# Triangle grams by blocks of 32 columns, gathered by two full-width ScalarE copies

### What does this kernel compute?

```python
def step(state, inp):
    r_t, w_t, k_t, v_t, kk_t, a_t = inp
    sa = jnp.einsum('bhvk,bhk->bhv', state, -kk_t)
    state = (state * w_t[:, :, None, :]
             + sa[..., None] * (kk_t * a_t)[:, :, None, :]
             + v_t[..., None] * k_t[:, :, None, :])
    return state, jnp.einsum('bhvk,bhk->bhv', state, r_t)
```

### Which lines change?

Each 64x64 gram is made in two blocks of 32 rows: the first 32 rows against all 64 columns, the last 32 rows against the last 32 columns, which are put where columns 0 to 31 of those rows were. So both diagonal blocks lie in columns 0 to 31. ScalarE gathers them with one copy of 128 partitions for each two pairs; VectorE's four copies for the second two pairs are gone, and its transpose waits for both ScalarE copies.

```diff
@@ ScalarE, tri_out(pp)
-                if pp == 0:
-                    for e in range(4):
-                        r = slice(e * SB, (e + 1) * SB)
-                        ins = nc.scalar.activation(tri_g[r, dst, :].rearrange("q (h n) t -> q h n t", h=2), src[r, :, :, e % 2 * SB:(e % 2 + 1) * SB], ACT.Copy)
-                    ins.then_inc(sem("tri_left"), 1)
-                else:
-                    after(sem("tri_right"), 4)
+                nc.scalar.activation(tri_g[:, dst, :].rearrange("q (h n) t -> q h n t", h=2), src[:, :, :, 0:SB], ACT.Copy).then_inc(sem("tri_left"), 1)
@@ VectorE
-            def tri_right():
-
-                after(sem("tri_mm"), PAIRS)
-                src = ps[:, 6:8, :].rearrange("q h (n t) -> q h n t", t=CH)
-                for e in range(4):
-                    r = slice(e * SB, (e + 1) * SB)
-                    chain(nc.vector.tensor_copy(tri_g[r, 2 * NSYS:4 * NSYS, :].rearrange("q (h n) t -> q h n t", h=2), src[r, :, :, e % 2 * SB:(e % 2 + 1) * SB]), "tri_right")
-
             def triangles():
 
-                after(sem("tri_left"), 1)
+                after(sem("tri_left"), 2)
...
                     receptance(0)
-                    tri_right()
@@ TensorE, triangle_grams(p)
                 for c in range(NCP):
-                    for odd in range(2):
-                        for h in range(2):
-                            r, cols = slice(h * HS, (h + 1) * HS), slice(c * P + odd * CH, c * P + (odd + 1) * CH)
-                            o = (p % 2 * NCP + c) * CH
-                            last = nc.tensor.matmul(ps[odd * CH:(odd + 1) * CH, b + h, o:o + CH], rB[r, p, cols], rA[r, p, cols], start=True, stop=True)
+                    for block in range(2):
+                        for odd in range(2):
+                            for h in range(2):
+                                r, first = slice(h * HS, (h + 1) * HS), c * P + odd * CH
+                                o = (p % 2 * NCP + c) * CH
+                                q = odd * CH + block * SB
+                                last = nc.tensor.matmul(ps[q:q + SB, b + h, o:o + CH - block * SB], rB[r, p, first + block * SB:first + (block + 1) * SB],
+                                                        rA[r, p, first + block * SB:first + CH], start=True, stop=True)
```

### What did one profiled run look like?

The page is one execution under the profiler, slowest core; times in us unless marked ns, Lnnn a source line. Parts: engine busy times, 40 slices in busy tenths (PEclk is TensorE's granted clock), DMA queues, the critical chain, the costliest instruction groups (busy, mean ns, idle before and its releaser), DMA issues.

```text
span 1491.1 us, 21683 instructions
## 1 busy us (share of the span) xinstructions
PE 1439.0 (97%) x8056; PEld 1193.3 (80%) x8056; DVE 544.7 (37%) x755; ACT 497.7 (33%) x683; POOL 778.8 (52%) x1026
## 2 busy tenths in 40 slices
PE   7998999999999999999999999968899999999997
PEld 5877888888888788888888878767687888888887
DVE  6985422222003832222100568954535222221003
ACT  6433433333113332222211485123433323222112
POOL 1662745545555855554555657361455555545553
PEclk9898999999999999999999999989999999999999
DMA  9772432223322323223322222100122232323221
GB/s 362 306 315 85 141 113 98 98 98 98 99 98 72 102 96 105 92 98 98 99 99 95 76 77 80 57 2 3 49 94 99 85 109 87 98 98 99 98 71 57
DMA packets 45705, 156.96 MB, mean 105 GB/s; under 512 B 5328, under 2 KB 8656, under 8 KB 45520
## 3 DMA queue, kind: packets, MB, share of 16 engines
q1 hardware_dynamic: 45648, 156.16, 30.5%
HBM read 154.04 MB, written 2.10 MB: 105 GB/s over the span
## 4 chain that ended last, share of the span: by engine, by line
PE 84%; DVE 9%; issue 3%; ACT 2%; POOL 1%; DMA 0%; DVEq 0%; SPq 0%; POOLq 0%; ACTq 0%
PE ps L1733 26%; PE ps L1734 26%; PE ps L1735 26%; PE ps L2154 2%; DVE tri_p L1154 1%; DVE tri_x L1154 1%; POOL w_lo L524 1%; DVE mid_sq L1157 1%; DVE act_lo L1157 0%; DVE mod_acc L1157 0%; DVE pads L1154 0%; PE ps L2106 0%; DVE rAR L1157 0%; DVE rB L1154 0%; DVE f_buf L1154 0%
## 5 line engine op out<-in xcount | busy, mean ns | idle before, releaser
L524 POOL TENSOR_TENSOR w_lo<-raw,w_hi 128x256 fp32r<-128x256 f32 x932 | 696.1, 781 | 585.2 <-ACT w_hi L703 585.0
L1733 PE MATMUL ps<-act_hi,w_hi 128*128 128x512 f32 x1328 | 524.7, 395 | 4.1 <-DVE act_lo L1157 2.6
L1735 PE MATMUL ps<-act_hi,w_lo 128*128 128x512 f32 x1328 | 519.0, 391 | 0.0
L1734 PE MATMUL ps<-act_lo,w_hi 128*128 128x512 f32 x1328 | 518.9, 391 | 0.0
L703 ACT ACTIVATE w_hi<-raw 128x1024 fp32r<-128x1024 f32 x233 | 244.8, 1054 | 435.1 <-PE ps L1735 404.8
L1733 PEld LDWEIGHTS ps<-act_hi,w_hi 128*128 128x128 f32 x1328 | 250.8, 189 | 60.5 <-issue 4.9
L1734 PEld LDWEIGHTS ps<-act_lo,w_hi 128*128 128x128 f32 x1328 | 250.6, 189 | 52.9 <-issue 1.9
L1735 PEld LDWEIGHTS ps<-act_hi,w_lo 128*128 128x128 f32 x1328 | 250.5, 189 | 52.7
L1733 PE MATMUL ps<-hid_hi,w_hi 128*128 (+2 forms) x588 | 220.3, 375 | 2.9 <-DVE hid_lo L1154 2.1
L1734 PE MATMUL ps<-hid_lo,w_hi 128*128 (+2 forms) x588 | 220.1, 374 | 0.0
L1735 PE MATMUL ps<-hid_hi,w_lo 128*128 (+2 forms) x588 | 220.1, 374 | 0.0
(11 more groups left out here) (278 smaller groups left out, 1009.8 us busy)
## 6 DMA issues: line engine op xcount, KB each, us to landing
raw<-weight_units SPq DMA_DIRECT2D x233, 512.0 KB, 3.5
wm_mid<-mod_units SPq DMA_DIRECT2D x18, 512.0 KB, 8.4
wm_ring<-mod_units SPq DMA_DIRECT2D x14, 512.0 KB, 8.6
wm_early<-mod_units SPq DMA_DIRECT2D x8, 512.0 KB, 7.8
wm_late<-mod_units SPq DMA_DIRECT2D x8, 512.0 KB, 7.8
x_tok<-tokens SPq DMA_DIRECT2D x4, 512.0 KB, 6.5
xT<-tokens_by_channel SPq DMA_DIRECT2D x1, 2048.0 KB, 8.5
result<-act_out SPq DMA_DIRECT2D x16, 128.0 KB, 1.8
```

The lines of the kernel that those rows point to most:

```text
L524: ins = nc.gpsimd.tensor_tensor(w_lo[:, slot, c], raw[:, slot, c], w_hi[:, slot, c].bitcast(f32), SUB)
L1733: nc.tensor.matmul(o, wh, xh, start=start, stop=False, **check)
L1734: nc.tensor.matmul(o, wh, xl, start=False, stop=False, **check)
L1735: return nc.tensor.matmul(o, wl, xh, start=False, stop=stop, **check)
```

### How long did it take before?

| what | value |
|---|---|
| time, median of three (lowest to highest) | 1494.02 us (1493.59 to 1494.42) |
| profiled execution: its own time, span | 1492.87 us, 1491.1 us |
| PE, DVE, ACT, POOL busy, share of the span | 97%, 37%, 33%, 52% |
| 905 to 935 us: PE, DVE, ACT busy | 29.77, 27.02, 11.12 us |
| 935 to 985 us: PE, DVE, ACT busy | 43.04, 44.89, 9.14 us |
| PE idle 905 to 985 us, by what ended it | DVE MK 4.9 us, DVE pooled 1.2 us |

### Did it help?

About level: a run takes 0.24% more time than it did.

| | before | after |
|---|---|---|
| median of 20 runs (lowest to highest) | 1492.53 us (1491.18 to 1494.59) | 1496.37 us (1494.76 to 1498.49) |
| ratio, with its 95% interval | | 1.0024 (1.0018 to 1.0031) |
| profiled execution: its own time, span | 1492.87 us, 1491.1 us | 1497.03 us, 1495.2 us |

The change makes the kernel slower by 0.24%, about 3.6 us (2.7 to 4.6 us).

What follows compares the result with a forecast made beforehand. The prediction took VectorE to bound the kernel where the change acts. Its sum was 1494.0 + 1.3 (later transpose) + 0.6 (extra grams) = 1495.9 us, range 1493.5 to 1497.8 us.

Steps and rivals of the forecast that it cites:

- the class that had 0.28: Whole kernel: the outcome slower by over 0.2%, chance 0.28; faster by over 0.2% had 0.07.
- VectorE bounds the kernel: From the tri_g copies to the solve's end VectorE runs almost back to back; a microsecond there should reach the end.
- ScalarE's full-width copies take 0.6 us each: Gather on ScalarE: each full-width copy takes about as long as one of the four quarter copies, 0.6 us.
- The transpose waits for ScalarE's second copy and comes 1.3 us later: VectorE's transpose, at 923.53 before, waits for pads, ScalarE's share, a rounding and the copy, until about 924.8: 1.3 us later.
- The extra grams cost 0.6 us: TensorE's grams: 128 instructions a batch instead of 64; 0.6 us taken for both batches together, pushing the same chain.
- the 2.85 us of the missing copies: Four removed VectorE copies: strongest way to faster, 2.85 us returning in full, 1491.2 us; faster by over 0.2% had 0.07.
- ScalarE's order: On ScalarE the second copy stands behind its share of the second receptance unit and a weight rounding, delaying the transpose.
- the 0.23 us that the second batch had waited before: TensorE's grams: the second batch's wait of 0.23 us in the kernel before, set against the extra gram cost.

### Why was the prediction right in direction, and where a step failed?

The main cause of the slower kernel is that TensorE ran out of instructions in the middle of the grams. It stopped for 2.84 us after 159 of the 256 gram matmul records, with no engine or semaphore ahead of it, until a 16 KB block of its program had landed and 1.41 us more had passed. With the new grams alone, and the old gather, the kernel took 1.0021 of the time before (1.0011 to 1.0030), nearly the 1.0024 of the whole change; with the new gather alone it took 0.9997 (0.9988 to 1.0007); and with all the new work, but the grams in two runs with 12 long matmuls between them, 0.9999 (0.9989 to 1.0008).

The forecast was 1495.9 us, a loss of 1.9 us, in a range of 1493.5 to 1497.8 us; measured were 1496.37 us, with a loss of about 3.6 us between kernels measured together. The likeliest outcome was given as a time within 0.2%, at 0.65; the measured loss of 0.24% is in the class that had 0.28. Point by point:

- *VectorE bounds the kernel from the copies that gather the diagonal blocks to the end of the triangular solve, and a microsecond lost on it reaches the end.* Right in the main: its transpose of the gathered blocks came 6.2 us later, the end of the solve 4.8 us, and the span of the profiled execution was 4.1 us longer. VectorE ran back to back there before, and after it idles 6.77 us for TensorE and 2.44 us for ScalarE. A delay can still be made up on the way, as the third point shows.
- *ScalarE's full-width copies take 0.6 us each.* Right: 0.58 and 0.60 us.
- *The transpose waits for ScalarE's second copy and comes 1.3 us later; VectorE idles where it copied.* Right as a mechanism and in size: with the new gather alone it started at 924.87 us, where 924.8 was forecast, and VectorE idled 2.44 us ahead of it. The step from there to the end failed: none of it reached the end. The transpose's followers on VectorE came into a break of GpSimd and took 0.29, 0.75 and 0.22 us instead of 0.49, 1.11 and 0.63 us, and by the end of the solve the 1.4 us were back (978.67 us against 978.74 us).
- *The extra grams cost 0.6 us.* As work this is exact: the 256 records took 2.93 us of running time where 128 took 2.32 us. As the time by which TensorE is late it is the step that failed: beside the 0.61 us there were 2.84 us of idle time, and then the unit behind the grams took 7.32 us from the start of its first matmul to the end of its last, where it had taken 5.74 us, since most of its first ten matmuls ran at the lower clock level (granted clock 0.50, 1.2 GHz). The unit ended 4.8 us later than before. The forecast priced the grams by how long they run and not by whether TensorE has them at hand.
- *If VectorE's later operations fall less often beside GpSimd's, the 2.85 us of the missing copies return in full and the kernel is faster.* Half of this came true: 1.4 us came back in that way. They paid for ScalarE's order; nothing was left for a gain.

So in the profiled execution the 0.6 us were really 0.61 + 2.84 + 1.58 us, less the 0.23 us that the second batch had waited before: 4.8 us. Of these VectorE's pads operation saw 3.8 us, since it had been 1.1 us behind TensorE before; ScalarE's order made 6.2 us of it at the transpose, 4.8 us were left at the end of the solve, and 4.1 us in the span of the profiled execution. That the forecast time came so near, 1495.9 against 1496.37 us, is luck in two ways. The kernel before measured 1494.0 us in the three runs that the forecast started from and 1492.5 us in all twenty. And the 1.9 us were a term of 1.3 us that did not reach the end and one of 0.6 us that stood for 4.8 us; the loss was forecast at half its size.

Why did TensorE stop? Its program comes in 16 KB packets, one for about 256 of its records (20 packets for 5113 records between 862.6 and 1097.0 us before). Elsewhere a packet lasts long: 24 matmuls of a unit with their loads are 48 records in 5.7 us. The grams use 256 records in 1.5 us. In the changed kernel the packet for the second half of the run stood behind a weight transfer of 512 KB that filled the DMA engines; it started at 915.93 us, and TensorE, which had stopped at 915.45 us, went on at 918.29 us. Three runs show this. With each old 64x64 gram made twice, TensorE stopped after 159 matmuls too, for 2.04 us, so it is not the blocks of 32 rows. With the same 256 gram records some 2.7 us later, behind 12 more long matmuls, the packet had landed at 917.15 us: TensorE's weight loads stood still after 147 of the run, 12 earlier, for only 0.20 us, went on at 918.46 us, and the loss was gone (1492.90 us against 1493.52 us). With the weight transfer held back behind the grams, the packet moved 1.1 us earlier, and the stop was 1.68 us (ratio 1.0010, 1.0001 to 1.0020). So the weights make 1.16 us of the 2.84 us; the rest is there without them, and when TensorE asks for a packet is not shown by any run. Whether the lower clock behind the stop is part of every execution is not shown either: it was seen in the one that was profiled.

### What carries over to other kernels?

Count instructions as well as microseconds when small matmuls are cut smaller: 256 in one run were used up faster here than the program arrived, and TensorE stopped with no releaser but "issue". Look where such a run stands against large transfers, and put long matmuls between its halves; here that alone (12 of them) gave the whole loss back, and so did 12 of them ahead of the whole run. And an operation that was taken off the busiest engine gave nothing here, since its follower then waited for a copy that stands late in another engine's order.

### What did the runs show of the hardware that was not expected?

- TensorE can wait for its own program: 1.68 to 2.84 us in four kernels, and each time it went on 1.37 to 1.41 us after a 16 KB packet of the instruction queue had landed. The place is one of the program: 159 records into the run, and 147 into it where 12 matmuls were put ahead.
- An instruction packet stands behind a bulk transfer: 915.93 us with the 512 KB of weights ahead of it, 914.81 us without.
- The lower clock does not follow every such stop. After 2.84 us of idle time it was seen, until 923.3 us; after 2.50, 2.04 and 1.68 us, in one profiled execution each, the unit behind the grams started at the upper level.
- Smaller gram matmuls cost less each, but not half: 11.4 ns a record (1.81 us for 159) with blocks of 64 by 32 on TensorE, against 16.1 ns (2.56 us for 159) with blocks of 64 by 64.
- The same VectorE operations took 1.5 to 2.9 times as long while GpSimd was splitting weights: 0.49, 1.11 and 0.63 us against 0.29, 0.75 and 0.22 us.
